# Loading each chunk of w_in in two halves, the first as soon as its half of the buffer is free

**Trace summary.** One profiled execution on the slowest core, in us unless ns is written; L12 is line 12 of the kernel. 1 busy time (PEld: TensorE's weight loads), 2 busy tenths in 40 slices (PEclk: granted clock), 3 DMA queues, 4 the chain that ended last, 5 costly groups with the idle time before them and its releaser, 6 DMA issues.

```text
span 4070.0 us, 34839 instructions
## 1 busy us (share of the span) xinstructions
PE 3043.4 (75%) x11618; PEld 1662.3 (41%) x11618; DVE 2128.9 (52%) x3278; ACT 872.8 (21%) x2174; POOL 1276.8 (31%) x1126
## 2 busy tenths in 40 slices
PE   4696466558799898849787777777777777777775
PEld 1675365434455467735432232232332333222221
DVE  1111611377697653344355655556667665555553
ACT  0100111211144351120122222222222222222212
POOL 0001000144366312203344443333444443343432
PEclk8798587778899899969999999999999999999998
DMA  8998568699999877858699999999999999999997
GB/s 335 371 400 317 176 220 284 228 412 340 381 363 380 337 246 283 300 190 305 266 422 421 422 422 421 422 421 421 422 422 422 422 421 422 421 422 422 422 421 315
DMA packets 406883, 1471.07 MB, mean 361 GB/s; under 512 B 43397, under 2 KB 231149, under 8 KB 265957
## 3 DMA queue, kind: packets, MB, share of 16 engines
q0 software_dynamic: 152784, 1098.41, 65.6%
q1 hardware_dynamic: 229138, 357.85, 24.8%
q10 hardware_dynamic: 24844, 13.33, 1.1%
HBM read 1434.43 MB, written 39.86 MB: 362 GB/s over the span
## 4 chain that ended last, share of the span: by engine, by line
issue 24%; POOL 13%; DMA 12%; DVE 1%; ACT 0%; POOLq 0%; PE 0%; SPq 0%; DVEq 0%; ACTq 0%; PEldq 0%
DMA slots_u<-in_expert_u_dram,experts 11%; POOL slots_u L2087 6%; POOL exp_v_more L2088 4%; POOL slots_v L2088 3%; DMA slots_u<-in_expert_u_dram,exp_experts_s 1%; DVE slots_u L535 0%; DMA exp_gain_s<-mods_d 0%; DVE exp_y L2109 0%; POOLq L2083 0%; DVE exp_y L2110 0%; PE exp_acc L2285 0%; ACT exp_acc L2187 0%; ACT exp_y L2186 0%; ACT L2189 0%; DVE exp_onehot L1832 0%
## 5 line engine op out<-in xcount | busy, mean ns | idle before, releaser
L2237 PE MATMUL exp_acc<-slots_v,exp_diag 128*128 128x512 f32 x1600 | 757.0, 618 | 260.7 <-ACT exp_diag L2177 251.0
L2237 PE MATMUL exp_acc<-exp_v_more,exp_diag 128*128 128x512 f32 x1568 | 743.7, 624 | 221.9 <-ACT exp_diag L2177 218.7
L535 DVE CUSTOM_DVE_ANT_0 slots_u<-slots_u,exp_h_odd 128x2048 f32<-128x2048 f32 x256 | 586.7, 2292 | 537.3 <-DMA slots_u<-in_expert_u_dram,experts 534.7
L2087 POOL DMA_INDIRECT slots_u<-in_expert_u_dram,experts x392 | 383.0, 977 | 1059.3 <-DVE slots_dots L535 970.3
L535 DVE CUSTOM_DVE_ANT_0 slots_u<-slots_u,slots_h 128x2048 f32<-128x2048 f32 x256 | 585.0, 2290 | 245.8 <-DMA slots_u<-in_expert_u_dram,experts 213.6
L2237 PEld LDWEIGHTS exp_acc<-slots_v,exp_diag 128*128 128x128 f32 x1600 | 296.2, 194 | 721.3 <-ACT exp_diag L2177 409.2
L1588 PE MATMUL front_low<-front_hT,front_w 128*128 128x384 f32 x1408 | 499.9, 505 | 115.6 <-DMA front_w<-in_w_in_dram 111.3
L2237 PEld LDWEIGHTS exp_acc<-exp_v_more,exp_diag 128*128 128x128 f32 x1568 | 296.0, 197 | 668.2 <-issue 451.2
L541 ACT ACTIVATE slots_gelu<-slots_dots 128x1 f32<-128x1 f32 x520 | 105.5, 203 | 1632.3 <-DVE slots_dots L535 1620.4
L522 POOL DMA_INDIRECT slots_u<-in_expert_u_dram,experts x120 | 242.5, 2020 | 670.6 <-DVE slots_sum L555 637.1
L555 DVE SCALAR_TENSOR_TENSOR slots_sum<-slots_v,slots_weight,slots_sum 128x2048 f32<-128x2048 f32 x116 | 272.0, 2345 | 241.8 <-ACT slots_weight L548 241.8
(11 more groups left out here) (357 smaller groups left out, 2362.1 us busy)
## 6 DMA issues: line engine op xcount, KB each, us to landing
proj_ada_w<-in_w_ada_dram SPq DMA_DIRECT2D x24, 2048.0 KB, 16.6
proj_w<-in_w_in_dram SPq DMA_DIRECT2D x22, 2048.0 KB, 13.5
front_w<-in_w_in_dram SPq DMA_DIRECT2D x22, 2048.0 KB, 27.9
ada_ada_w<-in_w_ada_dram SPq DMA_DIRECT2D x16, 2048.0 KB, 24.1
out_w<-in_w_out_dram SPq DMA_DIRECT2D x16, 2048.0 KB, 8.5
route_w<-in_w_q_dram SPq DMA_DIRECT2D x16, 2048.0 KB
route_ada_w<-in_w_ada_dram SPq DMA_DIRECT2D x8, 2048.0 KB, 19.3
slots_u<-in_expert_u_dram,experts POOLq DMA_INDIRECT x512, 17.3
```

The costliest lines, as they stand in the source:

```text
L535: self.nc.vector.tensor_tensor_reduce(u, u, h2, 1.0, 0.0, ALU.mult, ALU.add, self.dots[:, e:e + 1])\
L2087: pool.indirect_dma_start(slots.u[:, j], None, slots.U, at).then_inc(slots.u_in[j], 16)
L2237: last = nc.tensor.matmul(acc[:, c * N:(c + 1) * N], lhsT, rows[:, c * N:(c + 1) * N], **flags)
```

**Starting point.**

| what | value |
|---|---|
| median of 3 runs | 4076.63 us (4066.76 to 4080.12) |
| the profiled execution | 4072.08 us, span 4070.0 us |
| busy over the span: TensorE, VectorE, GpSimd, ScalarE | 75%, 52%, 31%, 21% |
| DMA over the span | 1471.07 MB, 361 GB/s |
| blocks of the fused stage: first and last product begin | 797.2 us, 1495.3 us |
| the products of the blocks (L1588), TensorE busy | 499.9 us |
| a chunk of w_in, issue to landing, min, median, max | 8.0, 27.9, 66.6 us |

**Task.**

```python
def decoder_layer(x, c, wl, bufs):
    sh1, sc1, gt1, sh2, sc2, gt2 = ada_mod(c, w_ada, b_ada)
    h = rms_norm(x, norm_g[0]) * (1 + sc1) + sh1
    mix, kv_rows, gv = token_mixers(h, w_in, gm_ln_g, gm_ln_b, w_s, b_s, bufs)   # proj = h @ w_in, attention, gMLP
    x = x + gt1 * rms_norm(mix @ w_out, norm_g[1])
    h = rms_norm(x, norm_g[2]) * (1 + sc2) + sh2
    x = x + gt2 * rms_norm(peer(h, w_q, sub_keys, expert_u, expert_v), norm_g[3])

def peer(h, w_q, sub_keys, expert_u, expert_v):   # per token 8 heads x 16 experts
    ub = expert_u[eb]                             # rows gathered by index
    a = gelu(einsum('td,thkd->thk', xb, ub))
    vb = expert_v[eb]
    return einsum('thk,thkd->td', gb * a, vb)
```

**Patch.** SyncE loads a chunk as two halves of its 16 row groups, with a semaphore for each half and buffer. The first half waits for the new semaphore `half_used`, which TensorE raises after the eighth product of a chunk's second block; the second half waits for the end of that block, as the whole chunk did. TensorE waits for the first half ahead of a chunk's first product and for the second half ahead of its ninth.

```diff
+        w_ready = [m.pair(f"w_ready{j}") for j in range(2)]
...
-            sp.dma_start(w[:, 0], w_view[:, :, B.column(0):B.column(0) + CK]).then_inc(w_ready[0], 16)
+            def load_half(c, a):
+                k = slice(a * KD // 2, (a + 1) * KD // 2)
+                sp.dma_start(w[:, c % 2, k], w_view[:, k, B.column(2 * c):B.column(2 * c) + CK])\
+                  .then_inc(w_ready[c % 2][a], 16)
+            load_half(0, 0)
+            load_half(0, 1)
...
             for c in range(1, STEPS // 2):
                 if c >= 2:
+                    sp.wait_ge(S["half_used"], c - 1)
+                load_half(c, 0)
+                if c >= 2:
                     sp.wait_ge(S["block_done"], 2 * c - 2)
-                sp.dma_start(w[:, c % 2], w_view[:, :, B.column(2 * c):B.column(2 * c) + CK])\
-                  .then_inc(w_ready[c % 2], 16)
+                load_half(c, 1)
...
                 if s % 2 == 0:
-                    pe.wait_ge(w_ready[c % 2], 16 * (c // 2) + 16)
+                    pe.wait_ge(w_ready[c % 2][0], 16 * (c // 2) + 16)
                 after(pe, S["copied"], s - 1)
                 for k in range(KD):
+                    if s % 2 == 0 and k == KD // 2:
+                        pe.wait_ge(w_ready[c % 2][1], 16 * (c // 2) + 16)
                     last = nc.tensor.matmul(...)
+                    if s % 2 and k == KD // 2 - 1:
+                        last.then_inc(S["half_used"], 1)
```

More of the change, by code:

```diff
@@ L1166, in front_stage @@
             "mod_in", "eps_set", "squared", "rooted", "inverse", "scaled", "shifted", "x_turned", "psT_free",
-            "block_done", "copied", "turned", "psB_free", "w_masked", "w_turned", "w_set", "g_const", "masks",
+            "block_done", "half_used", "copied", "turned", "psB_free", "w_masked", "w_turned", "w_set", "g_const", "masks",
             "mchain", "scored", "masked", "maxed", "exped", "p_turned", "p_copied", "mixed", "inverted", "normalised",
@@ L1170, in front_stage @@
             "col_stored", "back_stored", "outs_stored")}
-        x_in, w_ready, pair_in, att_stored = (m.pair(s) for s in ("x_in", "w_ready", "pair_in", "att_stored"))
+        x_in, pair_in, att_stored = (m.pair(s) for s in ("x_in", "pair_in", "att_stored"))
+        w_ready = [m.pair(f"w_ready{j}") for j in range(2)]
         fold_in = [m.sem(f"fold_in{a}") for a in range(IN)]
```

**Effect.** Run time stayed within half a per cent, down by 0.42%.

| what | before | with the change |
|---|---|---|
| median of 9 runs each | 4069.58 us (4064.83 to 4080.12) | 4055.97 us (4042.76 to 4061.97) |
| ratio, 95% interval | | 0.9958 [0.9944, 0.9973] |
| span of the profiled execution | 4070.0 us | 4056.0 us |
| first to last start of the blocks' products | 797.2 to 1495.3, 698.1 us | 797.1 to 1481.6, 684.5 us |
| TensorE's waits for w_in in the stage | 111.3 us, 9 | 56.7 us, 7 |

What follows compares the result with a forecast made beforehand. TensorE's waits for w_in were taken to bound the stage, with full DMA engines (401 GB/s) capping the gain near 50 us. 60% of that, 30 us, gave 4077 - 30 = 4047 us, range 4018 to 4074 us (8 times in 10).

Steps and rivals of the forecast that it cites:

- TensorE waits for chunks that share the DMA engines with the gathers: Fused stage, chunk boundaries: TensorE stops until the next 2 MB of w_in lands, nine waits, 111.3 us in all.
- A load gains about a block of slack, 10.5 us, and 71 us of waits go if loads take as long as now: Waits for w_in: six long ones lose 10.5 us each, 63 us, and three short ones go, about 8 us.
- Without the waits the DMA engines fill up to 401 GB/s, which caps the gain; the stretches ahead of 1150 us make 33 us of the cap: The 350 us ahead of 1150 us: DMA rises from 363 to 401 GB/s, shortening them by 33 us.
- The stretch from 1360 to 1430 us rises from 303 to 401 GB/s, which is worth 17 us of the cap: Late stretch of the fused stage: DMA rises from 303 to 401 GB/s, shortening it by 17 us.
- 60% of a cap of 50 us, 30 us: Fused stage: gathers and loads don't interleave ideally, so 60% of the gain's cap near 50 us is counted, 30 us.
- The gain reaches the end: Behind the fused stage's closing barrier nothing changes, so the whole gain of 30 us reaches the kernel's end.
- It could end slower if the early halves held up gathers that VectorE waits for: 20 chunks' early 1 MB, 2.5 us each, delay gathers: 50 us lost, about 4097 us; slower by over 0.3%: chance 0.06.

**Why the prediction was right in direction and too large.**

The main cause of the gain: TensorE no longer stands still until all 2 MB of a late chunk have landed; it works through the first 8 products of a block on the first half while the second is on its way. With that part alone (both halves leaving as late as the whole chunk did) the kernel was 0.33% faster, of 0.42% with the whole change, by the ratios of the runs. The earlier departure alone was worth 0.17%. The intervals of the two parts, 0.17 to 0.48% and 0.03 to 0.30%, overlap, so which is the larger is likely but not shown. The gain stayed small, 13.6 us of stage time out of 54.6 us of waits taken away: 39.1 us came back as other waits, 25.8 us of them for the attention's operands.

- *TensorE waits for chunks that share the DMA engines with the gathers* (111.3 us in nine waits): right. With half of the gathered bytes left out, a chunk landed in 13.7 us at the median in place of 27.9, no wait for w_in was left, and the kernels with and without the change took the same, 3965.95 and 3965.32 us.
- *A load gains about a block of slack, 10.5 us, and 71 us of waits go if loads take as long as now*: the waits lost 54.6 us. But loads did not stay as long as they were everywhere. For the chunks of blocks 4 and 6, 4.19 MB together, it held: from the first issue at 818.1 us to the last landing at 909.5 us they ran at 46 GB/s before, and from 812.9 to 904.7 us at 46 GB/s with the change. The rows are SyncE's first issue and the TensorE wait that the last landing ended, first before (two kernels, one fence each):

```profile
818.12 0.38 SPq L1209 DMA_DIRECT2D front_w<-in_w_in_dram  x1
...
909.55 19.94 PE L1588 MATMUL front_low<-front_hT,front_w 128*128 128x384 f32 x54 [18.55 <-DMA front_w<-in_w_in_dram]
```

```profile
812.91 5.53 SPq L1205 DMA_DIRECT2D front_w<-in_w_in_dram  x2
...
904.74 15.47 PE L1601 MATMUL front_low<-front_hT,front_w 128*128 128x384 f32 x38 [14.18 <-DMA front_w<-in_w_in_dram]
```

  Leaving 5.2 us earlier brought the data 4.8 us earlier and no more. The Trainium skill says on "DMA: Bandwidth & Descriptors", section "Queues, rings and completion order", that each DMA engine goes round the queues that have work, a packet at a time. The trace agrees as far as it goes: an earlier request did not get a larger share beside the gathers, 46 GB/s both times.

  For the chunk of block 18 the step failed. Before, it left at 1040.1 us, took 26.7 us to land and was in at 1066.9 us, ahead of its block. With the change its first half left at 1018.3 us, 21.8 us earlier, but the halves took 34.5 and 50.1 us to land, and the second was in at 1074.0 us, 7.1 us later than before. First before, then with the change:

```profile
1040.12 0.37 SPq L1209 DMA_DIRECT2D front_w<-in_w_in_dram  x1
```

```profile
1018.34 8.11 SPq L1205 DMA_DIRECT2D front_w<-in_w_in_dram  x2
...
1074.04 4.13 PE L1601 MATMUL front_low<-front_hT,front_w 128*128 128x384 f32 x6 [13.49 <-DMA front_w<-in_w_in_dram]
```

  From 1010 to 1080 us the DMA engines moved 412 GB/s at a share of 1.03 (363 GB/s at 0.94 before). TensorE's lead over the kernel before, 28.4 us in block 16, shrank to 5.5 us in block 18.
- *Without the waits the DMA engines fill up to 401 GB/s, which caps the gain; the stretches ahead of 1150 us make 33 us of the cap*: right that they fill up, but not as far. Single stretches reached 386 to 412 GB/s, at shares of 1.01 to 1.03, while the mean from 797 to 1150 us rose only from 359 to 376 GB/s, first before and then with the change:

```profile
797.00:1150.00 353.00, 263.46 (x813) 152.95 (x814) 267.60 (x400) 66.45 (x164) 154.07 (x95) 0.85 0.93 359
```

```profile
797.00:1150.00 353.00, 278.82 (x865) 161.84 (x866) 277.58 (x416) 70.89 (x171) 159.86 (x98) 0.89 0.97 376
```

  Taken the same way, 353 us shortened as 359 to 376, the rise is worth an estimated 16 us; TensorE's lead in block 37 was 14.0 us. Other waits grew: TensorE's for ScalarE's copies from 3.6 to 16.9 us, and ScalarE itself stood longer for the stores of the rows before, first before and then with the change:

```profile
ACT front_back L1317 <- DMA proj_d<-front_back: 25.7, 3, 10.5
```

```profile
ACT front_back L1328 <- DMA proj_d<-front_back: 68.5, 11, 10.1
```

- *The stretch from 1360 to 1430 us rises from 303 to 401 GB/s, which is worth 17 us of the cap*: this step failed whole. It went to 286 GB/s. The prediction took the 18.0 us wait for the chunk of block 38 for the only one there. Behind it stood a chain with the same end: block 35's rows are stored, the loads of the attention's operands wait for that store, and block 38 begins the attention of the next heads. With the chunk in time, TensorE waited 17.5 us for those operands instead. With the operands read from rows stored long before, that wait fell to 2.4 us, and from block 37 to the last product it took 114.7 us in place of 130.2; the same edit without the change left 127.9 us of 129.9 and gave nothing over the kernel (4072.63 against 4073.17 us). Two waits in parallel cost one, and taking either away alone gave 2 us or less.
- *60% of a cap of 50 us, 30 us*: the term was too large. 0.42% of 4069.58 us is 17.1 us, the medians differ by 13.6 us. Without the late 17 us the cap would have been 33 us and the same 60% 20 us. No run shows the 60%; measured were 14.0 us of the early 33 us and nothing of the late 17 us. That 4055.97 us came within 9 us of the forecast 4047 us is in part luck: the forecast started from 4077 us, the median of three runs, and nine runs gave 4069.58 us.
- *The gain reaches the end*: right, 13.6 us at the stage's last block and 14.0 us over the span.
- *It could end slower if the early halves held up gathers that VectorE waits for*: that wait is there but grew by 8.8 us only, not by 50. VectorE's waits for gathered rows, before and then with the change:

```profile
DVE slots_u L535 <- DMA slots_u<-in_expert_u_dram,experts: 18.7, 14, 3.3
```

```profile
DVE slots_u L535 <- DMA slots_u<-in_expert_u_dram,experts: 27.5, 18, 4.2
```

What stays open: how the 13.3 us of waits for ScalarE divide between its stores and its other work was only read from the waits, and wasn't tried. Nor was what made the chunk of block 18 late.

**What to carry to other kernels.**

A wait that ends with a landing hides every other wait that ends at about the same time: before counting it as a gain, look for what the very next instructions need and when that was there. Where the DMA engines are full, splitting a load pays because the engine can start on the part that is in; asking for it earlier did not always bring it as much earlier (4.8 us for 5.2 in one place, 7.1 us later for 21.8 in another). Halve the competing traffic once to see whether a load is long by itself or by its neighbours.

**What the hardware showed that was not expected.**

SyncE itself was held up by issuing the half loads. Before, the longest issue of a load into w took 0.614 us; with the change single issues took up to 22.5 us. These three found two or three half loads still on the way:

```profile
843.55 14.26 SPq L1205 DMA_DIRECT2D front_w<-in_w_in_dram  x1
...
879.80 20.54 SPq L1205 DMA_DIRECT2D front_w<-in_w_in_dram  x1
...
1048.25 22.52 SPq L1205 DMA_DIRECT2D front_w<-in_w_in_dram  x1
```

Whole chunks never met this, with at most two of them on the way and twice the bytes in each. But the count alone does not settle it: of the eleven issues that found two or three half loads on the way, two took 0.37 us and nine 2.5 to 22.5 us. Nor is it peculiar to half loads, as a load of the attention's operands took SyncE 8.5 us in the kernel before:

```profile
1374.17 8.53 SPq L1224 DMA_DIRECT2D front_arena<-qT_d  x1
```

What it is that fills up was not tried, nor what it costs here.
